# Hybrid attention block on 8 cores: weight low halves moved to VectorE, ada tiles moved to GpSimd's queue, attention issued one pair ahead

### What is the reference?

```python
mod = c @ w_ada + b_ada
sh1, sc1, gt1, sh2, sc2, gt2 = split(mod, 6)
h = rmsnorm(x, g_mix) * (1 + sc1) + sh1
proj = h @ w_in                       # q, k, v of branch A; q, k, v of branch B; forget logits
log_f = log_sigmoid(proj_f + b_f)
o_sb = stick_breaking_attention(q_sb, k_sb, v_sb)       # sigmoids and a suffix product
o_fx = forgetting_attention(q_fx, k_fx, v_fx, log_f)    # softmax with a cumulative bias
g_sb, g_fx = split(sigmoid(h @ w_gate + b_gate), 2)
merged = g_sb * (o_sb @ w_out_sb) + g_fx * (o_fx @ w_out_fox)
x = x + gt1 * (merged @ w_o)
h = rmsnorm(x, g_mlp) * (1 + sc2) + sh2
x = x + gt2 * (square(relu(h @ w_ff1 + b_ff1)) @ w_ff2 + b_ff2)
return rmsnorm(x, g_final)
```

### Which lines change?

- Low halves: `LO_ON_POOL = (1, 2, 3)`; all other 117 quarters are VectorE's, at written-out places of its program.
- Ada tiles of all parts but the first are loaded from GpSimd's queue: shift 1 as before in time, gate 1 (`load_mid`, two buffers) in the stick-breaking stage, and 24 tiles (`load_late`, four buffers, order scale 2, shift 2, gate 2) from the end of the last stick-breaking pair on. Their steps on VectorE lie mostly in the fox stage, and their column sums on TensorE at four places there. GpSimd's queue also takes the forget parts, the second read of x, and two rows.
- SyncE's queue holds only w_ada's first part, x, and the quarters in a row; the first x tile comes after four of the ada tiles.
- The first part of mod is summed on TensorE: 8 one-column matmuls for each tile, onto a bank that holds 1 + bias (`scale1_tile`). `WARM`, the number of matmuls that only keep TensorE busy at the start, goes from 32 to 10.
- Attention: `scores(p + 1)` is issued before `values(p)`, and both halves of `keys(p + 1)` before `turn_probs(p)`. Transposed weights go to banks 2, 3 and 7, attention outputs to bank 7, keys of all pairs but the first to 0 and 1.
- Output projections: columns 0 to 511 of all four out_fx tiles are done before columns 512 to 1023, with gate 3 split between; the sigmoid of the fox gate in two halves.

```diff
-ADA_SLOTS = 3
+ADA_SLOTS, MID_SLOTS, LATE_SLOTS = 3, 2, 4
+LATE_MODS = (SC2, SH2, GT2)
+LATE_AHEAD = 12
...
-LO_DVE_FROM = GROWS
-LO_DVE_EARLY = (FIRST["g0"] + 1, FIRST["g0"] + 2, FIRST["q_fx"] + 2, FIRST["q_fx"] + 3, FIRST["g2"])
+LO_ON_POOL = (1, 2, 3)
...
 def lo_on_pool(i):
-    return i % 2 == 1 and i < QUARTERS - 1 if i >= LO_DVE_FROM else i not in LO_DVE_EARLY
+    return i in LO_ON_POOL
...
         PAIR_BANKS = (4, 5, 6)
-        k_bank = lambda p: 2 * ((p + 1) % 2)
+        TURN_BANKS = (2, 3, 7)
+        AV_BANK = 7
+        k_bank = lambda p: 2 if p == 0 else 0
...
+            for k in range(KT):
+                if k == KT // 2:
+                    load_x(0)
+                sp.dma_start(ada_first[:, k, :], ada_t[:, k, D * SC1:D * SC1 + D]).then_inc(ada_in[k], 16)
             load_quarter(0)
-            for k in range(KT):
-                sp.dma_start(ada_first[:, k, :], ada_t[:, k, D * SC1:D * SC1 + D]).then_inc(ada_in[k], 16)
             load_quarter(1)
+            load_x(1)
             load_quarter(2)
-            load_x(1)
             load_quarter(3)
...
+            def load_mid(k):
+
+                pool.wait_ge(ada_used, KT + k - MID_SLOTS + 1 if k >= MID_SLOTS else KT)
+                g.dma_start(ada_mid[k % MID_SLOTS][:, :], ada_t[:, k, D * GT1:D * GT1 + D]
+                            ).then_inc(ada_mid_loaded[k % MID_SLOTS], 16)
+
+            def load_late(n):
+
+                if n < LATE_SLOTS:
+
+                    pool.wait_ge(wT_copied, 3 * PAIRS)
+                    pool.wait_ge(probs_turned, 3 * PAIRS)
+                    if n == LATE_SLOTS - 1:
+                        pool.wait_ge(av_done, PAIRS)
+                else:
+                    pool.wait_ge(ada_used, 2 * KT + n - LATE_SLOTS + 1)
+                col = D * LATE_MODS[n // KT]
+                g.dma_start(ada_late[n % LATE_SLOTS][:, :], ada_t[:, n % KT, col:col + D]
+                            ).then_inc(ada_late_loaded[n % LATE_SLOTS], 16)
...
+            def scale1_tile(k):
+
+                pe.wait_ge(ada_in[k], 16)
+                for n in range(KT):
+                    mm = pe.matmul(ps[:, 1, n:n + 1], ada_first[:, k, P * n:P * n + P], cols[:, ROW_C + k:ROW_C + k + 1],
+                                   start=False, stop=k == KT - 1, skip_group_check=True)
+                return mm
...
+            scores(0)
             for p in range(PAIRS - 1):
-                scores(p)
                 keys(p + 1, 0)
-                turn_probs(p)
...
                 keys(p + 1, 1)
...
+                turn_probs(p)
+                scores(p + 1)
                 values(p)
-            scores(3)
-            pe.wait_ge(mod_made, 3)
+            pe.wait_ge(k_copied, 2 * PAIRS)
             own_dense("g1", G_BANKS[1])
             turn_probs(3)
...
             turn_probs(7)
-            pe.wait_ge(gate_copied, 3)
-            own_dense("g3", G_BANKS[3])
+            pe.wait_ge(a_copied, 2)
+            for kt in range(PAIRS - 1):
+                fox_out(kt, 0)
             values(7)
-
-            pe.wait_ge(a_copied, 2)
+            pe.wait_ge(wT_copied, 6 * PAIRS)
+            own_dense("g3", G_BANKS[3], 0, 4)
+            fox_out(PAIRS - 1, 0)
+            own_dense("g3", G_BANKS[3], 4, KT)
             for kt in range(PAIRS):
-                fox_out(kt)
+                fox_out(kt, 1)
```

More of the change, by code:

```diff
@@ L27 @@
 FF_CHUNKS = D_FF // HALF
-WARM = 32
+WARM = 10
 BIAS_ROWS = 6
@@ new lines, in _ @@
+            for n in range(LATE_AHEAD):
+                load_late(n)
+            pool.wait_ge(f_parts_made, 3)
+            g.dma_start(fparts_dram, f_parts[:, :, :]).then_inc(f_stored, 16)
+            for n in range(LATE_AHEAD, LATE_AHEAD + 4):
+                load_late(n)
+            pool.wait_ge(f_stored, 16)
+            g.dma_start(k_f[:, :, :], fparts_dram.rearrange("(g h) r t -> (h r) g t", h=2)).then_inc(f_loaded, 16)
+            for n in range(LATE_AHEAD + 4, 3 * KT):
+                load_late(n)
@@ L518, in keep_warm @@
                     pe.matmul(ps[:, bank, 0:P], ident[:, :], ident[:, :], start=True, stop=True)
[L521 to L525 removed]
+            def scale1_tile(k):
[4 more added lines that the diff above has]
+                return mm
+            pe.wait_ge(bias_sc1_made, 1)
+            pe.matmul(ps[:, 1, 0:KT], ident[:, :], bias_sc1[:, :], start=True, stop=False, skip_group_check=True)
+            for k in range(KT - 2):
+                scale1_tile(k)
+            turn_x(0)
+            scale1_tile(KT - 2)
+            scale1_tile(KT - 1).then_inc(scale1_summed, 1)
+            keep_warm(3, WARM)
             sb_values(0, 0, KT // 2)
```

452 lines of the change are left out of this document (240 added, 212 removed).

### What did one profiled run look like?

The page is one execution under the profiler, slowest core; times in us unless marked ns, Lnnn a source line. Parts: engine busy times, 40 slices in busy tenths (PEclk is TensorE's granted clock), DMA queues, the critical chain, the costliest instruction groups (busy, mean ns, idle before and its releaser), DMA issues.

```text
span 553.8 us, 5843 instructions; the slowest of 8 cores (522.0 to 553.8 us)
## 1 busy us (share of the span) xinstructions
PE 502.5 (91%) x2313; PEld 416.8 (75%) x2313; DVE 358.6 (65%) x348; ACT 244.8 (44%) x338; POOL 213.6 (39%) x88
## 2 busy tenths in 40 slices
PE   2799999997799996999998999999788959999995
PEld 2788888875689785867886787787667848877795
DVE  2656959978773867603201224227889899999992
ACT  4186536543331424005123373227655836666531
POOL 2040022734511105200013554015734797889950
PEclk9988888888687786778888899999987777888887
DMA  8994552899745559400137421109999895999911
GB/s 220 299 321 134 158 147 29 218 248 258 242 106 143 162 153 234 125 1 0 47 83 220 109 101 39 39 9 286 316 348 292 261 306 178 307 295 290 308 68 38
DMA packets 49956, 98.85 MB, mean 178 GB/s; under 512 B 4380, under 2 KB 12650, under 8 KB 49930
## 3 DMA queue, kind: packets, MB, share of 16 engines
q1 hardware_dynamic: 48058, 95.08, 57.8%
q10 hardware_dynamic: 1872, 3.41, 2.6%
HBM read 97.90 MB, written 0.57 MB: 178 GB/s over the span
## 4 chain that ended last, share of the span: by engine, by line
PE 51%; DVE 29%; DMA 9%; issue 5%; ACT 3%; SPq 2%; POOL 0%; DVEq 0%; ACTq 0%
PE ps L457 13%; PE ps L458 13%; PE ps L459 12%; DVE w_lo L1467 9%; DMA w_raw<-w_o 3%; PE ps L630 3%; DMA ada_first<-w_ada 3%; DVE ada_sum L1259 2%; PE ps L616 2%; PE ps L473 2%; DMA ada_late<-w_ada 2%; DVE surv_late L1423 2%; DVE h_lo L1366 2%; DVE prob_late L1425 2%; PE ps L487 1%
## 5 line engine op out<-in xcount | busy, mean ns | idle before, releaser
L432 POOL TENSOR_TENSOR w_lo<-w_raw,w_hi 128x1024 fp32r<-128x1024 f32 x75 | 210.2, 2822 | 275.0 <-ACT w_hi L895 275.0
L895 ACT ACTIVATE w_hi<-w_raw 128x1024 fp32r<-128x1024 f32 x120 | 121.3, 1055 | 80.5 <-DMA w_raw<-w_in 42.5
L1467 DVE TENSOR_TENSOR w_lo<-w_raw,w_hi 128x1024 fp32r<-128x1024 f32 x45 | 97.4, 2196 | 30.7 <-ACT w_hi L895 30.6
L457 PE MATMUL ps<-w_hi,h_hi 128*128 128x512 f32 x192 | 87.2, 454 | 0.5 <-issue 0.4
L459 PE MATMUL ps<-w_hi,h_lo 128*128 128x512 f32 x192 | 85.0, 443 | 0.0
L458 PE MATMUL ps<-w_lo,h_hi 128*128 128x512 f32 x192 | 84.9, 442 | 0.0
L457 PE MATMUL ps<-h_hi,w_hi 128*128 128x512 f32 x128 | 55.8, 436 | 1.3 <-POOL w_lo L432 1.3
L1259 DVE SCALAR_TENSOR_TENSOR ada_sum<-ada_late,cols,ada_sum 128x1024 f32<-128x1024 f32 x28 | 47.6, 1701 | 9.5 <-DMA ada_late<-w_ada 7.8
L458 PE MATMUL ps<-h_lo,w_hi 128*128 128x512 f32 x128 | 53.7, 419 | 0.0
L459 PE MATMUL ps<-h_hi,w_lo 128*128 128x512 f32 x128 | 53.6, 419 | 0.0
L457 PEld LDWEIGHTS ps<-w_hi,h_hi 128*128 128x128 f32 x192 | 43.3, 225 | 9.4 <-issue 0.6
(11 more groups left out here) (205 smaller groups left out, 824.9 us busy)
## 6 DMA issues: line engine op xcount, KB each, us to landing
w_raw<-w_ff SPq DMA_DIRECT2D x64, 512.0 KB, 5.9
ada_late<-w_ada SPq DMA_DIRECT2D x32, 512.0 KB, 5.5
w_raw<-w_in SPq DMA_DIRECT2D x24, 512.0 KB, 6.3
w_raw<-w_gate SPq DMA_DIRECT2D x16, 512.0 KB, 7.0
x_in<-x SPq DMA_DIRECT2D x8, 512.0 KB, 17.4
ada_first<-w_ada SPq DMA_DIRECT2D x8, 512.0 KB, 11.8
ada_ring<-w_ada SPq DMA_DIRECT2D x8, 512.0 KB, 5.8
w_raw<-w_o SPq DMA_DIRECT2D x8, 512.0 KB, 16.7
```

The source lines that it names most:

```text
L432: g.tensor_tensor(w_lo[s][:, :], w_raw[s][:, :], w_hi[s][:, :].bitcast(F32), ALU.subtract).then_inc(w_lo_pool, 1)
L457: pe.matmul(dst, a[0], b[0], start=start, stop=False)
L895: A(w_hi[s][:, :], w_raw[s][:, :], ACT.Copy).then_inc(w_hi_made, 1)
L1467: V.tensor_tensor(w_lo[s][:, :], w_raw[s][:, :], w_hi[s][:, :].bitcast(F32), ALU.subtract).then_inc(w_lo_dve, 1)
```

### How fast was the old version?

| | |
|---|---|
| median of 3 runs | 537.34 us |
| lowest and highest | 534.57 and 547.46 us |
| profiled execution: span of its slowest core (6) | 553.8 us |
| spans of its eight cores | 522.0 to 553.8 us |
| TensorE, VectorE, ScalarE, GpSimd busy on core 6 | 502.5, 358.6, 244.8, 213.6 us |
| moved by DMA | 98.85 MB, mean 178 GB/s |

### Faster or slower?

Change in run time: -3.5%.

The changed kernel takes 518.07 us (median of 4 runs, 516.22 to 520.48); the kernel before took 540.33 us beside it (median of 4, 534.57 to 547.46). The ratio is 0.9647, with a 95% interval of 0.9571 to 0.9723: faster by 3.5%. The forecast was 516 us. The time is right; several terms of the sum are not, two of them by their sign, and they cancel.

The account below looks back on a forecast made before the run. TensorE was taken as busy in the long stretches, with holes from late VectorE work. Terms 1.5 + 10.9 + 4 + 4 + 6 - 4 = 22.4 us gave 516 us on the median (-4.0%), range 501 to 534.

Parts of the forecast that it names:

- Start: Up to the first projection matmul: one-column matmuls keep pace with the ada tiles; 1.5 us gained, between 0 and 3.
- Stick-breaking: Stick-breaking pairs: the second half of the next keys covers VectorE's shorter chain; the listed waits of 10.9 us go whole.
- Ada tiles in the fox stage: Fox stage: VectorE has room for the moved steps and tile loads stay hidden; at worst some 9 us late.
- new waits 4: q_fx, forget logits and scores stand behind more in-order VectorE work: 4 us lost, between 0 and 14.
- Output projections and merge: Output stage: the second column half of out_fx covers merge(0) and merge(1); 4 of 5.0 us of waits gained.
- Hidden chunks: MLP's hidden chunks: 4 of 5.6 us of waiting gained after the first chunk, nothing for six chunks.
- "nothing" in the second layer: MLP's second layer: TensorE bounds it at this clock, 49.8 us from 504 to the end, so no gain.
- rival C: More comes back: VectorE bounds the MLP on fast-clocked core 2; 12 to 15 us more, 502 us; chance 0.16.
- Slow clock behind holes: TensorE's 1.2 GHz stretches behind four long holes shrink: three times 2 us, 6 us gained.
- A: Half is given back, by a lower granted clock (+14) or new waits (+10): 527 us; chance 0.20.
- B: VectorE bounds the MLP, gain eaten up at about 1.67 us a low half; 560 us at 2.20; chance 0.06.

Follow-up runs that it names:

- e6: The changed kernel with six full matmuls of the identity behind each tile of the first mod (two edits); 521.53 us, ratio 0.9706.
- e3: The kernel before with only the new start and its order of loads; 546.36 us, ratio 1.0092.
- e5: The changed kernel with the second half of the next pair's keys moved back behind the turned probabilities; 524.08 us, ratio 0.9773.
- e11: The changed kernel with the low halves of quarters 14 to 23 made by GpSimd between its ada loads; 521.92 us at best.
- e7: The changed kernel without the transfers of the last 12 of the 24 later ada tiles, steps kept; 509.56 us, ratio 0.9463.
- e4: The kernel before with all low halves from quarter 42 on made by VectorE; 528.36 us against 542.74.
- e2: The changed kernel with every second low half from w_o on made by GpSimd again; 531.91 and 532.51 us, ratio 0.9836.
- e8: The changed kernel with every second MLP weight quarter from the 15th on made from ones, not loaded; 512.00 us, ratio 0.9545.

### Why the prediction came out right in its time, and where it failed

*Start: wrong by its sign.* The step "at 2.07 us for 8 they keep pace with the tiles" took a price from a stretch in which TensorE was at its 2.4 GHz level. e6 shows both prices, 1.84 and 3.41 us for 8, and the start of the changed kernel is at the upper one. Instead of 1.5 us gained the first projection matmul is 8.3 us later, with TensorE busy from the first tile on. The stage behind it takes up some (e3: 95.5 us in place of 97.6), and e3 puts the whole at 0.9%, about 5 us lost. The text named its own mark for that, "the first projection matmul later than 31.75", and it is what happened.

*Stick-breaking: right in kind, too small.* The waits of 10.9 us are gone whole. The stage of the scans lost 21.3 us, 20.0 against e3. By e5 4.4 of them are the second half of the cover's. 6.6 are work moved to other stages: the column sums are not gained, the stage before fox pays for them. Some 8 us are waits that went with half of the cover alone. What took these away stays open between the 24 ada steps that left VectorE and GpSimd's silence: e11 puts the noise back only under the full cover, which hides it, and no run put the steps back or joined the noise with half of the cover. I had counted TensorE's listed waits of one core, and added 31 us less of VectorE's work without a price. The stages on either side are 10.2 and 7.2 us shorter, part of it the same relief (e11: 6.1 us in the second if GpSimd computes beside it), and part of it work that only moved behind.

*Ada tiles in the fox stage "hidden", new waits 4: wrong, 13.0 with the column sums, 10.1 by the transfers.* VectorE had the time, as computed, and TensorE waited only 0.8 us for the sums. What I had left out is that each tile takes its share of the DMA engines from a weight quarter. Landing times on core 2, from the second f_log to the first row maximum, after and then before:

```profile
ada_late<-w_ada POOLq DMA_DIRECT2D x16, 512.0 KB, 6.5
w_raw<-w_in SPq DMA_DIRECT2D x6, 512.0 KB, 8.5
w_raw<-w_gate SPq DMA_DIRECT2D x4, 512.0 KB, 15.1
```

```profile
w_raw<-w_in SPq DMA_DIRECT2D x7, 512.0 KB, 4.8
w_raw<-w_gate SPq DMA_DIRECT2D x4, 512.0 KB, 5.8
```

The Trainium skill, page "DMA: Bandwidth & Descriptors", section "Queues, rings and completion order", says that each engine goes round between the queue rows that have work. By that rule, the trace agrees: the tiles of GpSimd's queue don't stand behind the weights in one line, they run between them (8.5 MB of them beside 6.8 MB of SyncE's in that stretch). e7 prices it: 10.1 us with 12 of the tiles gone. The 64.6 us that are left are 3.7 above e3's 60.9, and the column sums, two of them and a part of a third, take 3.9 there. The prediction had put them as moved, at no cost in all, and for their own time that is right. But a sum that TensorE had to wait for can be followed by its lower level. On core 2 of the changed kernel, a sum without a wait, then one 0.7 us late at the very end of this stage:

```profile
230.39 1.84 PE L477 MATMUL ps<-ones,ada_sum 128*128 128x1 f32 x16
...
232.41 0.40 PE L462 MATMUL ps<-w_lo,h_hi 128*128 128x512 f32 x1
232.65 0.40 PE L463 MATMUL ps<-w_hi,h_lo 128*128 128x512 f32 x1
```

```profile
282.78 2.89 PE L477 MATMUL ps<-ones,ada_sum 128*128 128x1 f32 x15
...
288.66 0.63 PE L462 MATMUL ps<-h_lo,w_hi 128*128 128x512 f32 x1
289.09 0.63 PE L463 MATMUL ps<-h_hi,w_lo 128*128 128x512 f32 x1
```

Behind the first the matmuls start 0.24 us apart, behind the second ten of them 0.43, so it costs its 2.9 us and about 2 more. On cores 3 and 6 the same sum, as late, has 0.23 behind it.

*Output projections and merge, 4 gained: wrong by its sign.* The wait for merged is gone, as said, but the stage is 4.4 us longer (0.3 of it given back in the fox pairs). The two have to be read together, since some 3 us of values moved from the pairs into this stage by the new order of issue, and a column sum took their place. On core 2 the new order has the waits for gates (2.7), m_lo (2.4) and h_nat (3.1 in place of 2.0) and 2.8 us for w_lo. e4, with before's order and VectorE's low halves, needs 112.8 us from the first row maximum to the first bias add; the changed kernel needs 125.3. From the two profiles I read 6.5 us of that as waits on core 2 (11.9 against 5.4) and some 5 as the column sum that moved there with what follows it. That the new order of the output stage costs more than it brings is read so, not tested by a run.

*Hidden chunks: the 4 us right, "nothing" in the second layer wrong.* The MLP gained 12.1 us. Between the first and the last bias add 4.9 of them lie (56.8 to 51.9 us in the mean of eight cores), close to the 4 of the forecast: the first interval went from 12.7 to 8.1 us, the later ones from 7.3 to 6.5 wherever the weights are there in time. 6.5 lies below the interval of 7.0 to 7.3, since VectorE's instructions start closer together than they are long (four low halves take 4.62 us in the timeline, not 4 x 1.21). Late weights give some back: one interval of core 2 is 9.8, and its mean is (459.5 - 409.2) / 7 = 7.2. The low half (1.21 predicted, 1.22 measured) and the square (0.75, 0.69) were right. The chunks of before were VectorE's on every core, whatever its clock: the earlier trace rows have VectorE busy for 63.72 of 64 us on core 6, and core 2 has the same intervals, 8.1 us in the mean. The step "TensorE wants 7.2 at this clock, so nothing for six chunks" passed over that row.

The other 7.2 us (52.4 to 45.2) came behind the last bias add, where the text had put "TensorE's at this clock, nothing". The second layer of before on core 6, then on core 2 (columns as in the earlier trace rows):

```profile
497.20:550.00 52.80, 49.03 (x279) 43.75 (x277) 45.88 (x30) 24.02 (x30) 35.05 (x11) 0.81 0.58 180
```

```profile
466.60:518.00 51.40, 43.61 (x276) 38.10 (x274) 45.84 (x29) 23.89 (x29) 35.23 (x11) 1.00 0.60 185
```

VectorE is as busy on both, TensorE only on core 6: there its slower matmuls hid most of the lateness of the low halves, for which it waited 1.2 us, and 4.4 on core 2. This is what rival C described. e2 and e4 give the edit in the tail its price, 14 us in e2 (11.1 MLP, 3.2 output stage) and 14.4 in e4's median.

*Slow clock behind holes, 6.* Not separable. On core 2 the mean granted clock is 0.966 after and 0.962 before.

*The rivals.* A's mechanism, new waits of up to 14 us, is what happened (10.1), by transfers and not by VectorE's order. B, VectorE as the bound of the MLP at 1.67 us a low half or more, didn't come: the low halves are at 1.22. But VectorE is the floor of the hidden chunks, 46.8 of 47 us in e8. C's extra gain came too, 7.2 us in the second layer. The forecast had 21.7 us on the median and 22.3 were measured. The start (1.5 gained, about 5 lost), the stage before fox (4 against 13.0) and the output stage (4 gained, 4.4 lost) are together 24 us worse than put; the pairs, the stages around them and the MLP are better by about as much. That the two sides cancel is luck. The range held the time, but by A and C at once, which I had priced as alternatives.

### What carries over to other kernels?

Look at several cores and at the stages, before a sum is made on the slowest core of one execution: what its clock hides is what the other cores will be bound by. Read every engine's busy time in a window, and not TensorE's alone: an engine at 63.72 of 64 us is the bound, whatever the other one wants. When work moves between stages, by an order of issue too, compare the stages together. Two streaming engines on one chain of data can be slower than one: price an instruction beside the other engine's, not alone. When a transfer moves to another queue, write down whose bandwidth it takes at that time, even if nobody waits for it itself. And take the price of a small matmul from a stretch at the same clock level as the one it goes to.

### What did the runs show of the hardware?

- Beside GpSimd's low halves VectorE's two-input instructions go from 1226 to 2230 ns and from 1282 to 2340 ns, while the scan stays at 2290 ns (2293 without) and the subtraction from PSUM at 690 (e11 and after). The Trainium skill's page "SBUF — State Buffer", section "SBUF: two separate sides", names two SBUF inputs as the condition, beside a GpSimd instruction that reads SBUF; for the two that doubled, the trace agrees. The scan names two tiles too, surv_late and ones, and isn't slowed: there the measurement decides, and why it escapes is open.
- TensorE leaves its 1.2 GHz level at different times on different cores under the same program (e6: about 12 us on core 2, 32 us on core 1). So here the work that was added to bring it up could not be planned to a time.
- With its traffic halved the MLP takes 90.7 us on all eight cores; with all of it 91.3 to 99.9. The spread between cores is that of the transfers.
